# Recurrence loads issued in portions a hop apart; the sample rows' state passes one output tile later

**Trace summary.** One profiled execution on the slowest core, in us unless ns is written; L12 is line 12 of the kernel. 1 busy time (PEld: TensorE's weight loads), 2 busy tenths in 40 slices (PEclk: granted clock), 3 DMA queues, 4 the chain that ended last, 5 costly groups with the idle time before them and its releaser, 6 DMA issues. The chain is left out here.

```text
span 1890.5 us, 30379 instructions
## 1 busy us (share of the span) xinstructions
PE 1719.2 (91%) x11692; PEld 982.2 (52%) x11692; DVE 1222.1 (65%) x2246; ACT 550.7 (29%) x1115; POOL 308.6 (16%) x338
## 2 busy tenths in 40 slices
PE   7999899999997998998589999999899977677897
PEld 4644454444445665443346667654354456566343
DVE  2024489889964766766696767777853336555985
ACT  0000372001114331111665555542221234343000
POOL 0101300000121001010003333320023302313100
PEclk9999999999998998999699999999999989898999
DMA  8424413230112313311653445453767377777412
GB/s 286 117 58 135 163 57 124 79 129 34 40 39 92 116 57 143 133 57 57 100 202 110 141 123 152 129 161 74 179 185 202 98 172 194 183 177 207 172 52 89
DMA packets 271895, 237.16 MB, mean 125 GB/s; under 512 B 130317, under 2 KB 227661, under 8 KB 271493
## 3 DMA queue, kind: packets, MB, share of 16 engines
q1 hardware_dynamic: 268492, 226.25, 41.3%
q0 software_dynamic: 3264, 9.02, 1.3%
HBM read 155.21 MB, written 84.53 MB: 127 GB/s over the span
## 5 line engine op out<-in xcount | busy, mean ns | idle before, releaser
L669 DVE TENSOR_SCALAR_CACHE_REDUCE ix_flags<-low,ix_cand 128x384 bf16<-128x384 f32 (+1 forms) x186 | 163.7, 943 | 12.2 <-DVE ix_cand L686 12.0
L276 PE MATMUL ei_ps<-ev_w,ev_xT 128*128 128x512 f32 x384 | 167.3, 598 | 3.9 <-DMA ev_w<-in_e_w_in 3.9
L586 PE MATMUL ix_ps<-ev_w,ev_xT 128*128 128x512 f32 x384 | 165.6, 593 | 0.0
L276 PEld LDWEIGHTS ei_ps<-ev_w,ev_xT 128*128 128x128 f32 x384 | 73.4, 192 | 95.8 <-issue 95.7
L1832 PE MATMUL ri_ps<-od_w,low 128*128 128x512 f32 x256 | 114.3, 606 | 6.7 <-ACT od_big L2036 6.3
L586 PEld LDWEIGHTS ix_ps<-ev_w,ev_xT 128*128 128x128 f32 x384 | 72.7, 190 | 91.0 <-issue 91.0
L1807 PE MATMUL ri_ps<-low,od_w 128*128 128x384 f32 (+1 forms) x384 | 116.8, 457 | 0.3 <-ACT od_big L1953 0.3
L1807 PE MATMUL ri_ps<-ri_xm,od_w 128*128 128x384 f32 (+1 forms) x384 | 115.0, 453 | 0.0
L1832 PE MATMUL ri_ps<-od_w,ri_xm 128*128 128x512 f32 x256 | 113.6, 598 | 0.0
L586 PE MATMUL ix_ps<-low,ev_xT 128*128 128x512 f32 x256 | 110.3, 593 | 0.0
L939 DVE CUSTOM_DVE_ANT_0 at_s<-at_pss,low 128x128 f32<-128x128 f32 (+7 forms) x64 | 48.4, 757 | 71.8 <-PE at_pss L831 70.6
(11 more groups left out here) (392 smaller groups left out, 3151.2 us busy)
## 6 DMA issues: line engine op xcount, KB each, us to landing
ev_w<-in_e_w_in SPq DMA_DIRECT2D x6, 2048.0 KB, 11.0
scratch_h<-ix_qiT SPq DMA_DIRECT2D x40, 256.0 KB
kz<-in_x_prompt SPq DMA_DIRECT2D x16, 512.0 KB, 5.5
od_w<-in_c_w_in SPq DMA_DIRECT2D x16, 512.0 KB
od_w<-in_c_w_in SPq DMA_DIRECT2D x4, 2048.0 KB
scratch_h<-ei_stage POOLq DMA_DIRECT2D x24, 256.0 KB, 2.3
ev_w<-scratch_h SPq DMA_DIRECT2D x3, 2048.0 KB, 18.8
go_uvg<-scratch_h SPq DMA_DIRECT2D x8, 768.0 KB
```

The costliest lines, as they stand in the source:

```text
L276: last = nc.tensor.matmul(ps[n % NB][0:rows(t), 0:cw], xT[:, kd, t * P:t * P + rows(t)], rhs, start=(kd == 0), stop=(kd == KD - 1))
L586: last = nc.tensor.matmul(ps[n % NB][:], xT[:, kd, t * P:(t + 1) * P], w_rest[s][:, kd], start=(kd == 0), stop=(kd == KD - 1))
L669: link(nc.vector.tensor_scalar(flags[:, at:at + x.shape[1]], x, s, 0.0, op, ALU.add, accum_out=cnt[:, j:j + 1]), wait=j == NTOP - 1)
```

**Old kernel.**

| | us |
|---|---|
| time, median of 3 (lowest, highest) | 1887.29 (1884.18, 1892.83) |
| the profiled execution's own time | 1892.48 |
| its span in the profile | 1890.5 |
| first and last state addition of the recurrence (L2638) | 1537.6 and 1738.1 |
| first instruction of the output stage on VectorE | 1751.53 |

**Computes.**

```python
def step(S, inp):                      # per head, S is 64 x 64; 16 heads
    r_t, w_t, k_t, v_t, kk_t, a_t = inp
    sa = jnp.einsum('bhvk,bhk->bhv', S, -kk_t)
    S = S * w_t[:, :, None, :] + sa[..., None] * (kk_t * a_t)[:, :, None, :] + v_t[..., None] * k_t[:, :, None, :]
    return S, jnp.einsum('bhvk,bhk->bhv', S, r_t)
S_fin, out = lax.scan(step, wkv0, ...)
# out: normalised per head, scaled, bonus added, multiplied by silu(g)
return out @ w_out, S_fin, ...
# then x = LayerNorm(ALPHA * x + out) * ln_g + ln_b
```

**Modification.** In the recurrence, block m's fetches for block m + 2 are no longer issued together: `R` and `A` wait until the first hop of block m is done, `Tt` and `v` until its second. The first half of the output weights goes in four parts, one behind the third hop of each of blocks 3 to 6; of the second half, part 0 is issued once the chunk products are done, part 1 after the first two source tiles, parts 2 and 3 when 30 and 31 hops are done, and then `Gg`, `Ab` of the last block and the store of block 5. In the output stage the sample tile is seventh and not fifth, every pass over the sample state comes one tile later, and the finished state is stored after the last tile's rows, not after the last but one's.

```diff
-            def load_last():
+            def first_sources():
                 sp.wait_ge(z_out[0], 32 * 3)
                 sp.wait_ge(o_mm, QP * (BLOCKS - 2))
                 for t in range(2):
                     out.load_src(sp, t)
-                load_g(BLOCKS - 1)
-            def load_wo(i):
+            def load_wo(i, part):
                 by_half = g["c_w_out"].rearrange("(k e o d) n -> e o d k n", e=2, o=2, d=CL)
-                for o in range(2):
-                    for e in range(2):
-                        sp.dma_start(sh.wo[i][half(e), 4 * o:4 * o + 4], by_half[e, o][:, :, i * AW:(i + 1) * AW]).then_inc(wo_in, 16)
+                o, e = divmod(part, 2)
+                sp.dma_start(sh.wo[i][half(e), 4 * o:4 * o + 4], by_half[e, o][:, :, i * AW:(i + 1) * AW]).then_inc(wo_in, 16)
...
-            for m in range(BLOCKS):
+            for m in range(BLOCKS - 1):
                 if m + 2 < BLOCKS:
                     load_bk(m + 2)
+                    sp.wait_ge(o_mm, QP * m + 1)
                     load_ra(m + 2)
+                    sp.wait_ge(o_mm, QP * m + 2)
                     load_tv(m + 2)
                 if m == 1:
                     out.side.send(sp)
-                if m == QUADS:
+                if m == 2:
                     out.side.fetch(sp)
-                    load_wo(0)
-                if m == BLOCKS - 1:
-                    sp.wait_ge(i_mm, SETS * BLOCKS)
-                    load_wo(1)
-                    load_last()
                 if m >= 2:
                     store(m - 2)
-                if m and m < BLOCKS - 1:
+                if m:
                     load_g(m)
+                if m >= QUADS - 1:
+                    sp.wait_ge(o_mm, QP * m + 3)
+                    load_wo(0, m - QUADS + 1)
+            sp.wait_ge(i_mm, SETS * BLOCKS)
+            load_wo(1, 0)
+            first_sources()
+            load_wo(1, 1)
+            sp.wait_ge(o_mm, HOPS - 2)
+            load_wo(1, 2)
+            sp.wait_ge(o_mm, HOPS - 1)
+            load_wo(1, 3)
+            load_g(BLOCKS - 1)
+            store(BLOCKS - 3)
             sp.wait_ge(o_mm, HOPS)
             out.side.load_state(sp)
...
-SAMPLE_AT = 4
+SAMPLE_AT = 6
...
         # SampleStep.vector
+        elif pos == 1:
+            link = self.link
             dve.wait_ge(self.s_in, 16)
             link(nc.vector.tensor_tensor(early, S, over_v(kk_), ALU.mult))
             link(nc.vector.tensor_reduce(sa, early, AX.X, ALU.add))
-        elif pos == 1:
+        elif pos == 2:
             link(nc.vector.tensor_tensor(early, S, over_v(wr), ALU.mult))
...
-        elif pos == 2:
+        elif pos == 3:
             self.link(nc.vector.tensor_tensor(S, S, over_v(self.w), ALU.mult))
-        elif pos == 3:
+        elif pos == 4:
...
-        elif pos == 4:
+        elif pos == 5:
...
-        elif pos == 5:
+        elif pos == 6:
...
-        elif pos == 6:
+        elif pos == 7:
             nc.vector.tensor_tensor(S, S, late, ALU.add).then_inc(self.S_d, 1)
...
         # Output.finish_sync
-            if pos == 1:
+            if pos == 2:
                 self.side.give_row(sp)
...
-            if pos == NT - 1:
+            if pos == NT:
                 self.side.give_state(sp)
```

**Estimate beforehand.** In the recurrence TensorE was taken as neither saturated nor always waiting for another engine, with unexplained "issue" gaps. The terms -11 - 6 + 4 = -13 us gave 1874 us, range 1858 to 1889 us.

**Outcome.** New time over old: 0.9925, so faster.

| | before | after |
|---|---|---|
| time, median (lowest, highest), us | 1889.62 (1884.18, 1892.83) | 1872.2 (1866.51, 1877.06) |
| the profiled execution's own time, us | 1892.48 | 1873.21 |
| its span, us | 1890.5 | 1871.3 |
| recurrence, first to last state addition, us | 200.5 | 187.7 |
| output stage, first transposes to the end of the last product, us | 139.8 | 127.9 |

The ratio of after to before is 0.9925, 95% interval 0.9900 to 0.9949: faster. Between the medians that is 17.4 us, 0.92%; the ratio itself, 0.75%, stands for about 14 us (10 to 19). The two traces split their difference of 19.2 us into -12.8 in the recurrence, -11.9 in the output stage, +4.9 at the end, and 0.6 in what lies around.

A forecast was written before the change was run, and what follows sets the result against it.

The forecast's parts named there:

- Half of a 21.9 us row of idle "issue" time in the recurrence would go: Recurrence products at L2401: 21.9 us idle in six places; fetches in portions a hop apart remove half, 11 us.
- The gaps are TensorE held up while a burst drains: Recurrence: back-to-back block fetches, plus 2 MB of output weights in two blocks, hold TensorE up; one gap lasted 7.2 us.
- About 6 us back in the output stage from the earlier banks: Output stage's first tiles: sample passes one tile later free banks earlier, returning about 6 of 8.4 us TensorE lost.
- 4 us for the state's store behind the last tile: Kernel's end: 2 MB state store lands in 7.2 us, replacing a final 3.6 us store; 4 us charged.
- The sum: Whole kernel: -11 in the recurrence, -6 in the output stage, +4 for the state's store, -13 us, giving 1874 us.
- The way to the other side, 1890 us: Gaps stay, late weights and sources delay the first output tile some 5 us, store costs 4, 6 gained: about 1890 us.

**Why the prediction was right.**

The kernel became faster by 17.4 us between the medians (about 14 us, 10 to 19, by the ratio of 0.9925). Two things did it. The recurrence's loads, issued in portions, shortened the stops in which TensorE waits for its own instructions (11.3 us with the loads alone). And the output stage hardly waits for the sample passes any more (5.7 us with that part alone, 4.9 us of store at the end already taken off). The prediction had 1874 us; 1872.2 was measured.

- *Half of a 21.9 us row of idle "issue" time in the recurrence would go, 11 us.* The size held: 11.3 us with the loads alone, interval 7.6 to 15.5. That is in part luck, since no row stood behind the half, and the row was the wrong measure. Over all products of the recurrence this idle time was 29.6 and 26.0 us in two traces with the loads of before, and 22.0, 22.0 and 19.3 in three with the changed ones: 6.7 us less on average. The stage took 200.5 and 194.3 us, then 187.7, 191.2 and 188.6: 8.2 less. In the traces of the kernels before and after alone it fell by 12.8, with 3.3 us less of TensorE's busy time at a higher mean clock (0.88 before, 0.91 after). The other traces don't repeat that: busy for 149.3 us with the loads of before, 150.2 and 149.5 with the changed ones.
- *The gaps are TensorE held up while a burst drains.* Right, and what is held up are its instructions. Below is the instruction queue of the page of the kernel after (packets, MB, share): one packet of 16 KB for every 251 of TensorE's matmuls and weight loads. All 99 gaps of eight traces stand at the same places of the program, 250 to 252 of these apart or a multiple of that, and end 1.2 to 1.8 us after such a packet has landed. The Trainium skill, page "Runtime: NRT & Kernel Launch", section "Instruction fetch mechanics", says that an engine's instructions come over a DMA queue in blocks of 16 KiB and that crossing a block's end is mostly hidden. The first the trace supports, 1.52 MB in 93 packets being 16 KB each; the second holds where the DMA engines are quiet (0.04 us lost at a place on average, over the 66 with a DMA share of under 0.2) and not behind bursts, with 29.6 us of such stops in the recurrence before.

```profile
q8 instruction: 93, 1.52, 0.3%
```

- *Why a burst does it.* How late a packet starts goes with the traffic. Take the DMA share from the moment TensorE passes one of these places to the start of the packet for the next: where it was under 0.2 (66 places in the eight traces) the packet started after 1.3 us in the median, and where it was over 1.0 (85 places) after 4.1. TensorE stops where the packet lands later than the work it still has lasts. The portions left the mean delay as it was, 2.9 us, and the longest became shorter: 9.2 and 7.9 us with the loads of before, 6.1, 6.0 and 5.8 with the changed ones. One place shows the range: the break after the twelfth of the same 16 products cost 7.19 and 1.99 us with the loads of before, 4.18 with the change, and 0.34 with the second half's fetches cut to a small part. With that traffic cut, the gaps of over 1 us left in that half were the two behind the weights (DMA share 1.07 and 1.05). Whether bytes or packets make the delay is open: 10 MB more, copied inside HBM in 240 packets, cost nothing that four executions show, and the cut fetches, 10.6 MB and 8065 packets less, gave 5.1 us where 10 had been expected.
- *Whether the blocks' portions or the weights' parts carry it* was not asked by the prediction and stays open: without the waits between a block's fetches the median was 8 us longer, with intervals that overlap, while the trace of that kernel has 23.9 us of this idle time and a longest delay of 6.0 us, near those of the change.
- *About 6 us back in the output stage from the earlier banks.* This is the term that was mis-sized: the stage fell by 11.9 us in the traces, and by 11.4 when that part was changed alone (139.8 to 128.4). The 6 us themselves came, 8.4 us of waiting for VectorE becoming 2.2. But the term left out the 1.8 us wait for the sample rows' source, so that 7.9 us of waiting went in all, and what follows a wait: behind each of three waits a half tile ran 8.59, 8.80 and 8.80 us (granted clock 0.83, 0.80 and 0.81) in place of 7.03 (1.00), 5.1 us in all, which went with them. The first transposes gave 1.1 us back (2.44 to 3.54, granted clock 0.78 and 0.50): 7.9 + 5.1 - 1.1 = 11.9.
- *4 us for the state's store behind the last tile.* Right: 4.9 us in the traces (10.8 to 15.7 after the last product). With the store put back one tile earlier, all else as changed, it was 10.8 again, and the kernel took 1866.0 us (1885.82 for the kernel before beside it).
- *The sum.* -13 us was forecast, and the parts changed alone gave 11.3 and 5.7, 17.0 us. The output stage's miss is what carries it past 13.
- *The way to the other side, 1890 us,* needed the gaps to stay and the first output tile to come late. Neither happened; the first product started 3.4 us after the first transposes (2.3 before), with no wait between, so the last weight part held up nothing.

**What to carry to other kernels.**

When TensorE stops in the middle of a run of equal products without a wait in the program, count: if such stops stand a fixed number of its instructions apart (251 matmuls and weight loads here) and end just after a packet of the instruction queue has landed, it waits for instructions. Then look at the data traffic ahead of the stop, and issue the same fetches in portions between the steps that they must precede; here that gave 11.3 us. Price a wait of TensorE with what follows it: here a wait of 3.8 us cost 1.6 us more in the next half tile, at a granted clock of 0.83, while waits of 0.8 and 1.4 us cost under 0.1. And look at what the queue's last transfer is: a 2 MB store moved behind the last tile's rows costs 5 us, and moving it back is one number.

**What the runs showed of the hardware that was not expected.**

- TensorE's stops for "issue" stand at the same places in eight different kernels, 99 of 99, and end 1.2 to 1.8 us after a 16 KB packet of the instruction queue has landed. The place is part of the program's layout; whether a stop is there and how long it is goes with the traffic, and varies with it from run to run: 7.19, 4.18, 1.99 and 0.34 us at one of them.
- A mean says little about these stops. The packets started 2.9 us after the place before on average, with the loads of before and with the changed ones; the longest delays, and the stops, became shorter.
- 10.5 MB more in 240 large packets cost nothing that four executions show, 10.6 MB less in 8065 fewer packets gave 5.1 us. That the number of packets counts and not the bytes would fit both, but no run changed it alone.
- The recurrence varies by some 6 us from one execution to the next (200.5 and 194.3 us with the same loads), while the output stage repeats to within 2 us (139.8, 139.7 and 138.2 with the order of before, 127.9 to 128.4 with the changed one). What is asked of the recurrence needs several executions; the output stage can be read from one trace.
